# Attention scores of a two-layer hybrid encoder on one core: two stacked 128-row passes a head against three 64-row passes that alternate between two heads

## The chip, the cores and the metric

The kernel runs on one core of one Trainium2 chip. The metric is the device time of one launch in microseconds (us). TensorE (PE in the profile; its weight loads are PEld) does the products and the transposes, VectorE (DVE), ScalarE (ACT) and GpSimd (POOL) the elementwise work, and SyncE (SP) starts most of the DMA transfers.

## What is computed

The reference is an encoder of two layers on 512 tokens of width 1024, in float32. The part that the change touches is the two attention groups of each layer, cut here to what matters (four query heads of 64 channels, two key-value heads, in both groups):

```
proj = h @ w_in[l]
a_q, a_k, a_v, ..., d_q, d_k, d_v = split_columns(proj)
# group A: a block of 128 queries sees the blocks before, at and after it, with ALiBi and a sink
scores = einsum(qb, kw) * 64 ** -0.5 + bias
# group D: queries and keys are RMS-normed and rotated, every query sees all 512 keys
sc = einsum(q_blk, k) * 64 ** -0.5
p = softmax(sc); out = einsum(p, v)
```

Around them stand a gated convolution, a Fourier mixer, an output projection, two layer norms and a squared-ReLU MLP of width 4096, which take most of the time.

## The kernel before, in words

All work is written out by hand for the five engines, with semaphores between them; no planner sets the order. Float32 products are made of fp32r operands: each operand is split into a high part (rounded to fp32r) and a low part (what is left), and a product is three passes, high by high, high by low and low by high (`three`, L455 to L459).

The attention of a layer is 32 units (`unit`, L119): 16 of group A, then 16 of group D. A unit is one query head (j, kv) and one block of 128 queries. Group A has 256 keys in its first and last block and 384 in the two between, group D always 512. Two units that differ only in kv, the key-value head, make a pair (`pair`, L137), 16 pairs a layer: pairs 0, 1, 6 and 7 have 256 keys, pairs 2 to 5 have 384, pairs 8 to 15 have 512.

TensorE goes through the pairs in steps (L743 to L754). In step p it makes the scores of pair p, then the products of the output projection that are put into this step (`side`), then the probabilities times values of pair p - 2 (`take_values`), in every second step a turn of finished heads (`turn_quad`), and the transposes of the probabilities of pair p - 1 (`turn_probs`). Between its scores and its transposes a unit passes over VectorE (`row_maximum`: bias and maximum) and ScalarE (`exponents`).

Scores of one unit are two passes on all 128 array rows (`scores`, L622 to L637). The stationary operand `both` has the high part of the queries in the 64 rows of its head and the low part in the other 64 rows, and the moving operand holds the keys of that head twice, once in each half of the rows. So the pass with the high keys gives high by high and low by high at once, and the second pass, with the low keys, adds high by low and low by low:

```
both = (dq_even, dq_odd)[kv][:, j, q] if in_d else aq[:, kv, j, q]
pe.matmul(dst, both, (dk_hi if in_d else ak_hi)[:, kv, k], start=True, stop=False)
pe.matmul(dst, both, (dk_lo if in_d else ak_lo)[:, kv, k], start=False, stop=True)
```

Even units write bank 0, odd units bank 1. A unit waits until the exponents of the unit two before it are done (`probs`, L631), as they read the same bank.

What this costs elsewhere: the keys are copied twice side by side (ScalarE L961 for group A, VectorE L1423 for group D), turned once for each head (`turn_keys`, L605 to L609, called at L613 and L655, eight transposes each time), and split for each head (ScalarE L1008 and L1028, VectorE L1465 and L1566). The queries of group A are split in quarters, a head's rows at a time, with the low part written to the other half of the rows (ScalarE L969, VectorE L1432). Those of group D are copied to two tiles (ScalarE L1087 and L1088), GpSimd makes the low part (L1840), and two DMA transfers from GpSimd's queue move it to the other half of the rows (L1845, L1846).

Scores of pair 0 stand early, between the two halves of the Fourier transform (L640 to L651). After them TensorE turns the keys of group D, makes the rest of the Fourier mixer (L705) and then `side(0)` (L674, sums of squares), which waits for the first low part of the keys of group D (`k_lo`, L662).

Of the kernel before, what the change touches and what calls it, by code (L numbers as in the profile page):

```python
# [98 lines left out]
    rope_cos=TOK, rope_sin=2 * TOK, qk_roped=2 * TOK, tk_copied=2 * TOK, aq_hi=4, aq_lo=4, bu_copied=2,  # L99
    conv_step=8, conv_out=2, group_square=4, square_added=2, square_sum=2,  # L100
    mix_hi=12, mix_lo=10, fourier_lo=2, square_mean=10, group_rstd=10,
    qk_turned=6, k_hi=4, k_lo=4, dq_copied=2, dq_hi=4, dq_lo=2, dq_moved=32, freq=2, freq_copied=2, mixed=2, sine_copied=2, folded=2, fourier_step=4, fourier_out=2,
# [81 lines left out]
def build(nc, x_in, w_in, cols_in, rows_in, qk_gain_in, rope_in, dist_in, dft_in, head_dft_in, ident_first_in, out):  # L184
    ctx = ExitStack()
    with ctx:
# [44 lines left out]
        dq_odd = share("dq_odd", [P, 2, SEQ], F32R)  # L231
        ak_twice, _ = place("ak_twice", [P, TOK, GROUP], at=rest[0])
        dq = share("dq", [P, 2, SEQ])
        dq_lo, _ = place("dq_lo", [P, 2, SEQ], F32R, at=rest[0] - 4 * 2 * SEQ)
        dk_twice, _ = place("dk_twice", [P, TOK, GROUP], at=rest[0])
        dk_lo = share("dk_lo", [P, 2, SEQ], F32R)
# [11 lines left out]
        dq_even, _ = place("dq_even", [P, 2, SEQ], F32R, at=at_bo)  # L248
        dk_hi, _ = place("dk_hi", [P, 2, SEQ], F32R, at=at_hid + 4 * TOK * (GROUP + P))

        co, _ = place("co", [P, 2, SEQ], F32, at=at_lo + 4 * 4 * SEQ)
        ak_hi, _ = place("ak_hi", [P, 2, SEQ], F32R, at=at_hi + 4 * 6 * SEQ)
        ak_lo, _ = place("ak_lo", [P, 2, SEQ], F32R, at=at_lo + 4 * 6 * SEQ)
# [9 lines left out]
        aq, _ = place("aq", [P, 2, 2, SEQ], F32R, at=at_rows)  # L263
# [54 lines left out]

        def twice(heads):

            return heads.rearrange("p (h d) -> p h d", h=2).unsqueeze(2).to_broadcast([P, 2, 2, HEAD_DIM])
# [129 lines left out]
        def _(pe):  # L451
# [61 lines left out]
            for l in range(DEPTH):  # L513
# [91 lines left out]
                def turn_keys(dst, twice, kv):  # L605

                    for t in range(TOK):
                        last = pe.transpose(dst[:, t * P:(t + 1) * P], twice[:, t, kv * P:(kv + 1) * P], ident)
                    last.then_inc(sems["qk_turned"], 1)  # L609

                wait(pe, l, "bu_copied", 2)
                for kv in range(2):
                    turn_keys(bank[2 + kv], ak_twice, kv)  # L613
                wait(pe, l, "aq_lo", 4)
                for j in range(2):
                    for t in range(TOK):
                        if j == 0:
                            wait(pe, l, "qk_roped", 2 * t + 2)
                        last = pe.transpose(bank[j][:, t * P:(t + 1) * P], qkr[:, t, j * P:(j + 1) * P], ident)
                    last.then_inc(sems["qk_turned"], 1)  # L620

                def scores(u):  # L622
                    in_d, j, kv, qb, k0, k1 = unit(u)
                    if u == 0:
# [246 lines left out]
        def _(act):  # L871
# [71 lines left out]
            with act.Fori(0, DEPTH) as l:  # L943
# [14 lines left out]
                for t in range(TOK):  # L958
                    wait(act, l, "products", 4 + t + 1)
                    act.copy(tk[:, t, :], bank[4 + t][:, 0:GROUP + P]).then_inc(sems["tk_copied"], 1)  # L960
                    act.copy(ak_twice[:, t, :].rearrange("p (h c d) -> p h c d", h=2, c=2),  # L961
                             twice(bank[4 + t][:, GROUP + P:BANK])).then_inc(sems["tk_copied"], 1)
                split(l, 6, 8)
                split(l, 7, 8)
                for j in range(2):
                    wait(act, l, "products", 8 + j + 1)
                    for kv in range(2):
                        own = slice(kv * HEAD_DIM, (kv + 1) * HEAD_DIM)
                        act.activation(aq[own, kv, j, :], bank[j][own, :], ACT.Copy, scale=HEAD_DIM ** -0.5).then_inc(sems["aq_hi"], 1)  # L969
# [36 lines left out]
                for kv in range(2):  # L1006
                    wait(act, l, "qk_turned", kv + 1)
                    act.copy(ak_hi[:, kv, :], bank[2 + kv][:]).then_inc(sems["k_hi"], 1)  # L1008
                wait(act, l, "conv_out", 2)
                square(1, bo[:, 1, :])  # L1010
                for j in range(2):
                    wait(act, l, "qk_turned", 2 + j + 1)
                    act.copy(dq[:, j, :], bank[j][:]).then_inc(sems["dq_copied"], 1)

                def copy_frequencies(ct):
                    wait(act, l, "freq", ct + 1)
                    wait(act, l, "qk_roped", 2 * TOK)
# [8 lines left out]
                wait(act, l, "qk_turned", 6)  # L1026
                for kv in range(2):
                    act.copy(dk_hi[:, kv, :], bank[6 + kv][:]).then_inc(sems["k_hi"], 1)  # L1028
# [39 lines left out]
                for p in range(PAIRS):  # L1068
# [14 lines left out]
                    if p in (2, 4):  # L1083
# [3 lines left out]
                        act.copy(dq_even[:, j, :], dq[:, j, :]).then_inc(sems["dq_hi"], 1)  # L1087
                        act.copy(dq_odd[:, j, :], dq[:, j, :]).then_inc(sems["dq_hi"], 1)  # L1088
# [124 lines left out]
        def _(dve):  # L1213
# [164 lines left out]
            with dve.Fori(0, DEPTH) as l:  # L1378
# [24 lines left out]
                for t in range(TOK):  # L1403
                    heads = qkr[:, t, :].rearrange("p (h d) -> p h d", h=QK_HEADS)
                    wait(dve, l, "qk_unit", t + 1)
                    if t >= 1:
                        wait(dve, l, "qk_roped", 2 * t)
# [5 lines left out]
                    for f in range(2):  # L1413
# [8 lines left out]
                    dve.tensor_tensor(qkr[:, t, 0:GROUP], rope_a[:, 0:GROUP], rope_b[:, 0:GROUP], ALU.add).then_inc(sems["qk_roped"], 1)  # L1422
                    dve.tensor_tensor(dk_twice[:, t, :].rearrange("p (h c d) -> p h c d", h=2, c=2),  # L1423
                                      twice(rope_a[:, GROUP:QK]), twice(rope_b[:, GROUP:QK]), ALU.add).then_inc(sems["qk_roped"], 1)
                split(l, 6)
                split(l, 7)
                for j in range(2):

                    for kv in range(2):
                        own, other = slice(kv * HEAD_DIM, (kv + 1) * HEAD_DIM), slice((1 - kv) * HEAD_DIM, (2 - kv) * HEAD_DIM)  # L1430
                        wait(dve, l, "aq_hi", 2 * j + kv + 1)
                        dve.scalar_tensor_tensor(out=aq[other, kv, j, :], in0=bank[j][own, :], scalar=HEAD_DIM ** -0.5,  # L1432
                                                 in1=aq[own, kv, j, :].bitcast(F32), op0=ALU.mult, op1=ALU.subtract)\
                           .then_inc(sems["aq_lo"], 1)
# [28 lines left out]
                for kv in range(2):  # L1463
                    wait(dve, l, "k_hi", kv + 1)
                    dve.tensor_tensor(ak_lo[:, kv, :], bank[2 + kv][:], ak_hi[:, kv, :].bitcast(F32), ALU.subtract)\  # L1465
                       .then_inc(sems["k_lo"], 1)
# [97 lines left out]
                for kv in range(2):  # L1564
                    wait(dve, l, "k_hi", 2 + kv + 1)
                    dve.tensor_tensor(dk_lo[:, kv, :], bank[6 + kv][:], dk_hi[:, kv, :].bitcast(F32), ALU.subtract)\  # L1566
                       .then_inc(sems["k_lo"], 1)
# [199 lines left out]
        def _(pool):  # L1767
# [48 lines left out]
            with pool.Fori(0, DEPTH) as l:  # L1816
# [15 lines left out]
                for q in range(8):  # L1832
# [11 lines left out]
                    if q == 0:  # L1844
                        pool.dma_start(dq_even[HEAD_DIM:P, :, :], dq_lo[0:HEAD_DIM, :, :]).then_inc(sems["dq_moved"], 16)  # L1845
                        pool.dma_start(dq_odd[0:HEAD_DIM, :, :], dq_lo[HEAD_DIM:P, :, :]).then_inc(sems["dq_moved"], 16)  # L1846
# [126 lines left out]
```

## Time and profile before

| | |
|---|---|
| median of 3 runs | 1066.23 us |
| lowest and highest run | 1065.51 and 1066.37 us |
| profiled execution, span from the first to the last instruction | 1066.1 us |
| mean granted TensorE clock over the span | 0.997 of full speed |
| busy: PE, PEld, DVE, ACT, POOL | 1052.3, 892.5, 776.2, 536.6, 99.0 us |
| instructions on PE | 5249 |

The profile gives the span of the profiled execution and no time beyond it, so its own time is taken as the 1066.1 us. It is one execution; engines overlap, so the busy times add up to more than the span. Ends of products are modelled in the trace, while starts are recorded: the pace of TensorE is read from one start to the next. In the timeline, equal instructions that follow each other stand in one row with their count.

### The profile page before, as it was taken

How to read it: one execution, taken by the hardware profiler on the slowest of the kernel's cores; microseconds unless marked ns; L12 is line 12 of the kernel's file. 1: busy time of each engine (PE TensorE's matmuls, PEld its weight loads, DVE VectorE, ACT ScalarE, POOL GpSimd, SP SyncE). 2: the span in 40 equal slices, each digit the busy share in tenths (PEclk: the TensorE clock that was granted, in tenths of full speed). 3: DMA queues.
4: the chain of work that ended last, by engine and by line, in shares of the span. 5: the costliest groups of instructions: out<-in, count | busy, mean ns of one | idle time of the engine just before them, and what ended most of it. 6: DMA issues, size and time to landing. Idle time of an engine off the chain costs nothing.

```text
span 1066.1 us, 15182 instructions
## 1 busy us (share of the span) xinstructions
PE 1052.3 (99%) x5249; PEld 892.5 (84%) x5249; DVE 776.2 (73%) x1075; ACT 536.6 (50%) x809; POOL 99.0 (9%) x90
## 2 busy tenths in 40 slices
PE   7999999999999999999999999999999999999997
PEld 6888889998888888888888888899888888888885
DVE  7845886878757758758787568777884784785687
ACT  3433666565355355355634247655643642652654
POOL 5200232100000000000002003221000000000003
PEclk9999999999999999999999999999999999999999
DMA  7432023031521420430333410311234134125122
GB/s 289 159 118 79 2 60 120 6 122 40 195 81 39 175 101 23 174 119 38 121 134 147 158 40 21 109 52 48 80 120 156 40 101 175 39 82 194 40 80 79
DMA packets 17378, 105.47 MB, mean 99 GB/s; under 512 B 2016, under 2 KB 2704, under 8 KB 5792
## 3 DMA queue, kind: packets, MB, share of 16 engines
q1 hardware_dynamic: 15984, 98.70, 25.6%
q0 software_dynamic: 1184, 5.86, 1.7%
q8 instruction: 36, 0.59, 0.2%
q14 instruction: 30, 0.25, 0.1%
q10 hardware_dynamic: 144, 0.07, 0.0%
HBM read 101.49 MB, written 2.10 MB: 97 GB/s over the span
## 4 chain that ended last, share of the span: by engine, by line
PE 98%; DMA 1%; DVE 0%; POOL 0%; ACT 0%; DVEq 0%; issue 0%; SPq 0%; POOLq 0%; ACTq 0%
PE bank L457 19%; PE bank L458 18%; PE bank L459 18%; PE bank L798 9%; PE bank L797 9%; PE bank L796 9%; PE bank L739 4%; PE bank L725 2%; PE bank L466 1%; PE bank L636 1%; PE bank L637 1%; PE bank L526 1%; PE bank L533 1%; PE bank L540 1%; DMA w_raw<-in_weights 1%; PE bank L649 1%
## 5 line engine op out<-in xcount | busy, mean ns | idle before, releaser
L457 PE MATMUL bank<-h_hi,w_hi 128*128 128x512 f32 (+1 forms) x688 | 257.8, 375 | 0.0
L458 PE MATMUL bank<-h_lo,w_hi 128*128 128x512 f32 (+1 forms) x688 | 257.5, 374 | 0.0
L459 PE MATMUL bank<-h_hi,w_lo 128*128 128x512 f32 (+1 forms) x688 | 257.4, 374 | 0.0
L796 PE MATMUL bank<-w_hi,hid_hi 128*128 128x512 f32 x448 | 174.4, 389 | 0.0
L798 PE MATMUL bank<-w_hi,hid_lo 128*128 128x512 f32 x448 | 174.3, 389 | 0.0
L797 PE MATMUL bank<-w_lo,hid_hi 128*128 128x512 f32 x448 | 174.3, 389 | 0.0
L1233 DVE TENSOR_TENSOR w_lo<-w_raw,w_hi 128x2048 fp32r<-128x2048 f32 x62 | 141.9, 2288 | 39.2 <-ACT w_hi L912 32.7
L912 ACT CAST w_hi<-w_raw 128x2048 fp32r<-128x2048 f32 x56 | 107.1, 1913 | 85.6 <-PE bank L798 61.5
L457 PEld LDWEIGHTS bank<-h_hi,w_hi 128*128 128x128 f32 x688 | 129.5, 188 | 23.1
L458 PEld LDWEIGHTS bank<-h_lo,w_hi 128*128 128x128 f32 x688 | 129.5, 188 | 23.1
L459 PEld LDWEIGHTS bank<-h_hi,w_lo 128*128 128x128 f32 x688 | 129.5, 188 | 23.1
L1662 DVE TENSOR_TENSOR x<-bank,x 128x512 f32<-128x512 f32 x112 | 75.5, 687 | 48.7 <-PE bank L798 48.7
L798 PEld LDWEIGHTS bank<-w_hi,hid_lo 128*128 128x128 f32 x448 | 84.1, 188 | 17.5
L796 PEld LDWEIGHTS bank<-w_hi,hid_hi 128*128 128x128 f32 x448 | 84.1, 188 | 17.4
L797 PEld LDWEIGHTS bank<-w_lo,hid_hi 128*128 128x128 f32 x448 | 84.1, 188 | 17.4
L1132 ACT ACTIVATE y<-bank 128x512 f32<-128x512 f32 x64 | 38.3, 598 | 113.0 <-PE bank L459 113.0
L1775 POOL DMA_DIRECT2D rows<-in_rows x4 | 2.3, 570 | 582.6 <-DVE hid_lo L1651 582.3
L1636 DVE TENSOR_TENSOR hid_sum<-y 128x256 f32<-128x256 f32 x64 | 24.3, 421 | 43.5 <-ACT y L1134 43.3
L1555 DVE SCALAR_TENSOR_TENSOR x<-bank,group_r,x 128x512 f32<-128x512 f32 x64 | 46.9, 748 | 12.1 <-PE bank L459 11.1
L1651 DVE TENSOR_TENSOR hid_lo<-hid_sum,hid_hi 128x1024 fp32r<-128x1024 f32 x32 | 39.2, 1226 | 22.4 <-ACT hid_hi L1145 22.4
L1252 DVE TENSOR_TENSOR w_raw<-w_third,w_raw 128x2048 f32<-128x2048 f32 x24 | 54.8, 2285 | 0.0
L457 PE MATMUL bank<-w_hi,mix_hi 128*128 128x512 f32 x128 | 50.9, 397 | 0.0
(180 smaller groups left out, 1648.1 us busy)
## 6 DMA issues: line engine op xcount, KB each, us to landing
w_raw<-in_weights SPq DMA_DIRECT2D x63, 1024.0 KB, 4.8
w_third<-in_weights SPq DMA_DIRECT2D x23, 1024.0 KB, 4.7
rows<-in_rows POOLq DMA_DIRECT2D x4, 1024.0 KB, 4.8
w_raw<-in_weights SPq DMA_DIRECT2D x4, 512.0 KB, 9.4
out_h<-x SPq DMA_DIRECT2D x8, 256.0 KB, 2.0
x<-in_x SPq DMA_DIRECT2D x3, 512.0 KB, 10.8
dft<-in_dft SPq DMA_DIRECT2D x2, 512.0 KB, 6.5
qk_gain<-in_qk_gain POOLq DMA_DIRECT2D x3, 192.0 KB, 3.4
```

Source lines behind the costliest of these rows:

```text
L457: pe.matmul(dst, s_hi, m_hi, start=first, stop=False)
L458: pe.matmul(dst, s_hi, m_lo, start=False, stop=False)
L459: return pe.matmul(dst, s_lo, m_hi, start=False, stop=last)
L739: last = pe.matmul(bank[4 + (u // 4) % 2][:, c:c + HEAD_DIM], pT[:, u % 2, i * P:(i + 1) * P], v, start=(i == 0), stop=(i == k1 - k0 - 1))
L796: pe.matmul(bank[dst + t][:], s_hi, m_hi, start=start, stop=False, skip_group_check=goes_on)
L797: pe.matmul(bank[dst + t][:], s_hi, m_lo, start=False, stop=False, skip_group_check=goes_on)
L798: done = pe.matmul(bank[dst + t][:], s_lo, m_hi, start=False, stop=stop, skip_group_check=goes_on)
L912: act.copy(w_hi[:, SLOT[i], :], raw_of(i)).then_inc(sems["w_hi"], 1)
L1233: dve.tensor_tensor(w_lo[:, SLOT[i % CHUNK_OPERANDS], :], raw_of(i), w_hi[:, SLOT[i % CHUNK_OPERANDS], :].bitcast(F32), ALU.subtract).then ...
L1252: dve.tensor_tensor(dst, a, b, ALU.subtract).then_inc(sems["w_sum"], 1)
L1555: dve.scalar_tensor_tensor(out=xs, in0=b[:], scalar=group_r[:, g, t:t + 1], in1=xs, op0=ALU.mult, op1=ALU.add)\
L1662: dve.tensor_tensor(xs, bank[dst + t][:], xs, ALU.add).then_inc(sems["added"], 1)
```

## The change

The two heads of a pair are scored together, each in the 64 array rows of its key-value head, with the three ordinary passes. The passes of the two heads alternate. Keys are held once, with head 0 in rows 0 to 63 and head 1 in rows 64 to 127, so that one turn and one split serve both heads. The moves of the low queries go away, and before its first pass a pair waits for the exponents of both units of the pair before.

```diff
-                for kv in range(2):
-                    turn_keys(bank[2 + kv], ak_twice, kv)
-                wait(pe, l, "aq_lo", 4)
+                turn_keys(bank[2], ak)
+                wait(pe, l, "aq_lo", 2)
...
-                def scores(u):
-                    in_d, j, kv, qb, k0, k1 = unit(u)
+                def scores(p):
+
+                    in_d, j, _, qb, k0, k1 = unit(2 * p)
...
+                    if p == PAIRS // 2:
                         wait(pe, l, "k_lo", 2)
-                        wait(pe, l, "dq_copied", 2)
-                    if u == 16:
-                        wait(pe, l, "k_lo", 4)
-                        wait(pe, l, "dq_moved", 32)
-                    if u >= 2:
-                        wait(pe, l, "probs", u - 1)
+                        wait(pe, l, "dq_lo", 2)
+                    if p >= 1:
+                        wait(pe, l, "probs", 2 * p)
                     q, k = slice(qb * P, (qb + 1) * P), slice(k0 * P, k1 * P)
-
-                    both = (dq_even, dq_odd)[kv][:, j, q] if in_d else aq[:, kv, j, q]
-                    dst = bank[u % 2][:, 0:(k1 - k0) * P]
-                    pe.matmul(dst, both, (dk_hi if in_d else ak_hi)[:, kv, k], start=True, stop=False)
-                    pe.matmul(dst, both, (dk_lo if in_d else ak_lo)[:, kv, k], start=False, stop=True).then_inc(sems["scores"], 1)
+                    q_hi, q_lo, k_hi, k_lo = (dq_hi, dq_lo, dk_hi, dk_lo) if in_d else (aq_hi, aq_lo, ak_hi, ak_lo)
+                    for n, (s, m) in enumerate(((q_hi, k_hi), (q_hi, k_lo), (q_lo, k_hi))):
+                        for kv in range(2):
+                            own = slice(kv * HEAD_DIM, (kv + 1) * HEAD_DIM)
+                            done = pe.matmul(bank[kv][:, 0:(k1 - k0) * P], s[own, j, q], m[own, k], start=n == 0, stop=n == 2)
+                            if n == 2:
+                                done.then_inc(sems["scores"], 1)
...
                     if ct == 1:
                         scores(0)
-                        scores(1)
...
-                for kv in range(2):
-                    turn_keys(bank[6 + kv], dk_twice, kv)
+                turn_keys(bank[7], qkr[:, :, GROUP:QK])
...
                     if k < 2:
-                        wait(pe, l, "k_lo", 2 + k + 1)
+                        wait(pe, l, "k_lo", 2)
...
-                    for u in pair(p):
-                        if u >= 2:
-                            scores(u)
+                    if p >= 1:
+                        scores(p)
```

ScalarE: the copy of the keys of group A is 128 instead of 256 wide, the high queries of group A are two instructions of 128 rows instead of four of 64, the high keys are one copy a group instead of two, and the high queries of group D one copy for each j instead of two. VectorE: the rotated queries and keys are one addition for each 128 tokens instead of two, the low queries of group A two instructions instead of four, the low keys one a group instead of two. GpSimd:

```diff
-                            wait(pool, l, "dq_hi", 2 * j + 2)
-                            pool.tensor_tensor(dq_lo[:, j, :], dq[:, j, :], dq_even[:, j, :].bitcast(F32), ALU.subtract).then_inc(sems["dq_lo"], 1)
-                        wait(pool, l, "dq_lo", 2)
+                            wait(pool, l, "dq_hi", j + 1)
+                            pool.tensor_tensor(dq_lo[:, j, :], dq[:, j, :], dq_hi[:, j, :].bitcast(F32), ALU.subtract).then_inc(sems["dq_lo"], 1)
...
-                        pool.dma_start(dq_even[HEAD_DIM:P, :, :], dq_lo[0:HEAD_DIM, :, :]).then_inc(sems["dq_moved"], 16)
-                        pool.dma_start(dq_odd[0:HEAD_DIM, :, :], dq_lo[HEAD_DIM:P, :, :]).then_inc(sems["dq_moved"], 16)
```

## Rows read from the trace of the kernel before

**Rows 1.** The page: busy time by engine, and the chain that ended last.
```profile
PE 1052.3 (99%) x5249; PEld 892.5 (84%) x5249; DVE 776.2 (73%) x1075; ACT 536.6 (50%) x809; POOL 99.0 (9%) x90
...
PE 98%; DMA 1%; DVE 0%; POOL 0%; ACT 0%; DVEq 0%; issue 0%; SPq 0%; POOLq 0%; ACTq 0%
```

**Rows 2.** Stretch of layer 0's attention: PE, PEld, DVE, ACT, POOL busy, clock, DMA.
```profile
100.00:200.00 100.00, 100.00 (x655) 90.42 (x654) 77.81 (x176) 62.47 (x163) 25.46 (x22) 1.00 0.16 54
```

**Rows 3.** Timeline of TensorE, group D, pairs 12 and 13: start, duration, instruction.
```profile
173.24 0.48 PE L636 MATMUL bank<-dk_hi,dq_even 128*128 128x512 f32 x1
173.56 0.39 PE L637 MATMUL bank<-dk_lo,dq_even 128*128 128x512 f32 x1
173.79 0.40 PE L636 MATMUL bank<-dk_hi,dq_odd 128*128 128x512 f32 x1
...
174.26 1.89 PE L739 MATMUL bank<-dv,pT 128*128 128x64 f32 x16
175.99 0.39 PE L715 MATMUL bank<-ident_first,head_out 128*128 128x128 f32 x2
176.21 1.04 PE L725 MATMUL bank<-ident_first,stage 128*128 128x128 f32 x8
177.00 0.48 PE L636 MATMUL bank<-dk_hi,dq_even 128*128 128x512 f32 x1
```

**Rows 4.** Timeline of TensorE, group A: pairs 0, 1, 2, 4, 6.
```profile
105.77 0.41 PE L636 MATMUL bank<-ak_hi,aq 128*128 128x256 f32 x1
...
106.37 1.89 PE L649 MATMUL bank<-dft,folded 128*128 128x256 f32 x8
...
114.41 0.28 PE L636 MATMUL bank<-ak_hi,aq 128*128 128x256 f32 x1
...
114.88 0.40 PE L457 MATMUL bank<-w_hi,mix_hi 128*128 128x512 f32 x1
...
117.63 0.60 PE L725 MATMUL bank<-ident_first,stage 128*128 128x128 f32 x4
117.99 0.42 PE L636 MATMUL bank<-ak_hi,aq 128*128 128x384 f32 x1
...
118.81 0.39 PE L457 MATMUL bank<-w_hi,mix_hi 128*128 128x512 f32 x1
...
128.63 0.42 PE L636 MATMUL bank<-ak_hi,aq 128*128 128x384 f32 x1
...
129.41 0.39 PE L457 MATMUL bank<-w_hi,mix_hi 128*128 128x512 f32 x1
...
139.64 0.36 PE L636 MATMUL bank<-ak_hi,aq 128*128 128x256 f32 x1
...
140.20 0.39 PE L457 MATMUL bank<-w_hi,mix_hi 128*128 128x512 f32 x1
```

**Rows 5.** Timeline of TensorE: turn of group A's keys, what follows, and side(0).
```profile
102.43 1.03 PE L608 MATMUL bank<-ident_first,ak_twice 128*128 128x128 f32 x8
103.30 1.04 PE L619 MATMUL bank<-ident_first,qkr 128*128 128x128 f32 x8
...
110.76 0.95 PE L674 MATMUL bank<-ones,sqg 128*128 128x1 f32 x8
```

**Rows 6.** Timeline of VectorE: first after pair 0's scores, group D's low keys, pair 12.
```profile
106.34 0.42 DVE L1521 SCALAR_TENSOR_TENSOR stage<-dist,bank 128x256 f32<-128x256 f32 x1 [1.37 <-PE bank L637]
...
109.80 1.29 DVE L1566 TENSOR_TENSOR dk_lo<-bank,dk_hi 128x512 fp32r<-128x512 f32 x2
...
173.99 0.69 DVE L1530 TENSOR_REDUCE mx<-bank 128x1 f32<-128x512 f32 x1 [0.71 <-PE bank L637]
```

**Rows 7.** Timeline of ScalarE: end of the exponents of units 3, 11 and 25.
```profile
118.11 0.19 ACT L1001 ACTIVATION_READ_ACCUMULATOR stage<-stage,neg_mx 128x1 f32 x1
...
139.32 0.19 ACT L1001 ACTIVATION_READ_ACCUMULATOR stage<-stage,neg_mx 128x1 f32 x1
...
176.38 0.19 ACT L995 ACTIVATION_READ_ACCUMULATOR stage<-bank,neg_mx 128x1 f32 x1
```

More of the change, by code:

```diff
@@ L98 @@
     qk_gain=TOK, qk_square=TOK, dv_copied=TOK, qk_sum=TOK, qk_eps=TOK, qk_rstd=1, qk_unit=TOK,
[L99 removed]
+    rope_cos=TOK, rope_sin=2 * TOK, qk_roped=TOK, tk_copied=2 * TOK, aq_hi=2, aq_lo=2, bu_copied=2,
     conv_step=8, conv_out=2, group_square=4, square_added=2, square_sum=2,
     mix_hi=12, mix_lo=10, fourier_lo=2, square_mean=10, group_rstd=10,
[L102 removed]
+    qk_turned=4, k_hi=2, k_lo=2, dq_copied=2, dq_hi=2, dq_lo=2, freq=2, freq_copied=2, mixed=2, sine_copied=2, folded=2, fourier_step=4, fourier_out=2,
     scores=UNITS, biased=16, row_max=UNITS, neg_max=UNITS, sink_exp=16, probs=UNITS, denom=4,
@@ L230, in build @@
         dv = share("dv", [P, TOK, P])
-        dq_odd = share("dq_odd", [P, 2, SEQ], F32R)
-        ak_twice, _ = place("ak_twice", [P, TOK, GROUP], at=rest[0])
+        ak, _ = place("ak", [P, TOK, P], at=rest[0])
         dq = share("dq", [P, 2, SEQ])
         dq_lo, _ = place("dq_lo", [P, 2, SEQ], F32R, at=rest[0] - 4 * 2 * SEQ)
-        dk_twice, _ = place("dk_twice", [P, TOK, GROUP], at=rest[0])
-        dk_lo = share("dk_lo", [P, 2, SEQ], F32R)
+        dk_lo = share("dk_lo", [P, SEQ], F32R)
         pT = share("pT", [P, 2, BANK])
@@ L246, in build @@
         bo = share("bo", [P, 2, SEQ])
-        dq_even, _ = place("dq_even", [P, 2, SEQ], F32R, at=at_bo)
-        dk_hi, _ = place("dk_hi", [P, 2, SEQ], F32R, at=at_hid + 4 * TOK * (GROUP + P))
+        dq_hi, _ = place("dq_hi", [P, 2, SEQ], F32R, at=at_bo)
+        dk_hi, _ = place("dk_hi", [P, SEQ], F32R, at=at_hid + 4 * TOK * (GROUP + P))
         co, _ = place("co", [P, 2, SEQ], F32, at=at_lo + 4 * 4 * SEQ)
-        ak_hi, _ = place("ak_hi", [P, 2, SEQ], F32R, at=at_hi + 4 * 6 * SEQ)
-        ak_lo, _ = place("ak_lo", [P, 2, SEQ], F32R, at=at_lo + 4 * 6 * SEQ)
+        ak_hi, _ = place("ak_hi", [P, SEQ], F32R, at=at_hi + 4 * 6 * SEQ)
+        ak_lo, _ = place("ak_lo", [P, SEQ], F32R, at=at_lo + 4 * 6 * SEQ)
         sqg, _ = place("sqg", [P, 2, SEQ], F32, at=at_y)
@@ L262, in build @@
         rows, at_rows = place("rows", [P, 2 * D_MODEL])
-        aq, _ = place("aq", [P, 2, 2, SEQ], F32R, at=at_rows)
+        aq_hi, _ = place("aq_hi", [P, 2, SEQ], F32R, at=at_rows)
+        aq_lo, _ = place("aq_lo", [P, 2, SEQ], F32R, at=at_rows + 4 * 2 * SEQ)
         hid_sum, _ = place("hid_sum", [P, 4, HALF_TOK], F32, at=at_rows)
@@ L603, in _, with turn_keys @@
                     last.then_inc(sems["products"], 1)
-                def turn_keys(dst, twice, kv):
+                def turn_keys(dst, keys):
                     for t in range(TOK):
-                        last = pe.transpose(dst[:, t * P:(t + 1) * P], twice[:, t, kv * P:(kv + 1) * P], ident)
+                        last = pe.transpose(dst[:, t * P:(t + 1) * P], keys[:, t, :], ident)
                     last.then_inc(sems["qk_turned"], 1)
                 wait(pe, l, "bu_copied", 2)
-                for kv in range(2):
-                    turn_keys(bank[2 + kv], ak_twice, kv)
-                wait(pe, l, "aq_lo", 4)
+                turn_keys(bank[2], ak)
+                wait(pe, l, "aq_lo", 2)
                 for j in range(2):
@@ L617, in _ @@
                         if j == 0:
[L618 removed]
+                            wait(pe, l, "qk_roped", t + 1)
                         last = pe.transpose(bank[j][:, t * P:(t + 1) * P], qkr[:, t, j * P:(j + 1) * P], ident)
                     last.then_inc(sems["qk_turned"], 1)
[L622 to L637 removed]
+                def scores(p):
+                    in_d, j, _, qb, k0, k1 = unit(2 * p)
+                    if p == 0:
+                        wait(pe, l, "k_lo", 1)
+                        wait(pe, l, "dq_copied", 2)
+                    if p == PAIRS // 2:
+                        wait(pe, l, "k_lo", 2)
+                        wait(pe, l, "dq_lo", 2)
+                    if p >= 1:
+                        wait(pe, l, "probs", 2 * p)
+                    q, k = slice(qb * P, (qb + 1) * P), slice(k0 * P, k1 * P)
+                    q_hi, q_lo, k_hi, k_lo = (dq_hi, dq_lo, dk_hi, dk_lo) if in_d else (aq_hi, aq_lo, ak_hi, ak_lo)
[5 more added lines that the diff above has]
+                                done.then_inc(sems["scores"], 1)
                 pe.wait_ge(const_landed, l * 64 + 64)
@@ L960, in _ @@
                     act.copy(tk[:, t, :], bank[4 + t][:, 0:GROUP + P]).then_inc(sems["tk_copied"], 1)
-                    act.copy(ak_twice[:, t, :].rearrange("p (h c d) -> p h c d", h=2, c=2),
-                             twice(bank[4 + t][:, GROUP + P:BANK])).then_inc(sems["tk_copied"], 1)
+                    act.copy(ak[:, t, :], bank[4 + t][:, GROUP + P:BANK]).then_inc(sems["tk_copied"], 1)
                 split(l, 6, 8)
@@ L966, in _ @@
                     wait(act, l, "products", 8 + j + 1)
-                    for kv in range(2):
-                        own = slice(kv * HEAD_DIM, (kv + 1) * HEAD_DIM)
-                        act.activation(aq[own, kv, j, :], bank[j][own, :], ACT.Copy, scale=HEAD_DIM ** -0.5).then_inc(sems["aq_hi"], 1)
+                    act.activation(aq_hi[:, j, :], bank[j][:], ACT.Copy, scale=HEAD_DIM ** -0.5).then_inc(sems["aq_hi"], 1)
                 split(l, 8, 10)
@@ L1005, in _ @@
                 square(0, bo[:, 0, :])
-                for kv in range(2):
-                    wait(act, l, "qk_turned", kv + 1)
-                    act.copy(ak_hi[:, kv, :], bank[2 + kv][:]).then_inc(sems["k_hi"], 1)
+                wait(act, l, "qk_turned", 1)
+                act.copy(ak_hi[:], bank[2][:]).then_inc(sems["k_hi"], 1)
                 wait(act, l, "conv_out", 2)
@@ L1011, in _ @@
                 for j in range(2):
-                    wait(act, l, "qk_turned", 2 + j + 1)
+                    wait(act, l, "qk_turned", 1 + j + 1)
                     act.copy(dq[:, j, :], bank[j][:]).then_inc(sems["dq_copied"], 1)
@@ L1016, in copy_frequencies @@
                     wait(act, l, "freq", ct + 1)
-                    wait(act, l, "qk_roped", 2 * TOK)
+                    wait(act, l, "qk_roped", TOK)
                     act.copy(freq[:, ct, :], bank[4 + ct][:]).then_inc(sems["freq_copied"], 1)
@@ L1025, in _ @@
                 copy_frequencies(1)
-                wait(act, l, "qk_turned", 6)
-                for kv in range(2):
-                    act.copy(dk_hi[:, kv, :], bank[6 + kv][:]).then_inc(sems["k_hi"], 1)
+                wait(act, l, "qk_turned", 4)
+                act.copy(dk_hi[:], bank[7][:]).then_inc(sems["k_hi"], 1)
                 exponents(1)
@@ L1086, in _ @@
                         wait(act, l, "dq_copied", j + 1)
-                        act.copy(dq_even[:, j, :], dq[:, j, :]).then_inc(sems["dq_hi"], 1)
-                        act.copy(dq_odd[:, j, :], dq[:, j, :]).then_inc(sems["dq_hi"], 1)
+                        act.copy(dq_hi[:, j, :], dq[:, j, :]).then_inc(sems["dq_hi"], 1)
                     if p in (3, 5):
@@ L1406, in _ @@
                     if t >= 1:
-                        wait(dve, l, "qk_roped", 2 * t)
+                        wait(dve, l, "qk_roped", t)
                     dve.tensor_tensor(rope_a[:].rearrange("p (h d) -> p h d", h=QK_HEADS), heads,
@@ L1427, in _ @@
                 for j in range(2):
[L1429 to L1434, printed above, removed]
+                    wait(dve, l, "aq_hi", j + 1)
+                    dve.scalar_tensor_tensor(out=aq_lo[:, j, :], in0=bank[j][:], scalar=HEAD_DIM ** -0.5,
+                                             in1=aq_hi[:, j, :].bitcast(F32), op0=ALU.mult, op1=ALU.subtract)\
+                       .then_inc(sems["aq_lo"], 1)
                 split(l, 8)
@@ L1462, in _ @@
                     dve.tensor_tensor(bo[:, j, :], bank[6 + j][:], bo[:, j, :], ALU.mult).then_inc(sems["conv_out"], 1)
[L1463 to L1466, printed above, removed]
+                wait(dve, l, "k_hi", 1)
+                dve.tensor_tensor(ak_lo[:], bank[2][:], ak_hi[:].bitcast(F32), ALU.subtract).then_inc(sems["k_lo"], 1)
                 def mix_low(g, j, src):
@@ L1562, in side @@
                                     variance(t, l * 6 + (8 + 2 * t + 2), first_of_layer(l, t))
[L1564 to L1567, printed above, removed]
+                wait(dve, l, "k_hi", 2)
+                dve.tensor_tensor(dk_lo[:], bank[7][:], dk_hi[:].bitcast(F32), ALU.subtract).then_inc(sems["k_lo"], 1)
                 side(0)
```

7 lines of the change are left out of this document (1 added, 6 removed).

## The prediction, made before the changed kernel was run

> **What bounds the kernel now.** I read the page first: TensorE is busy for 1052.3 of 1066.1 us, and 98% of the chain that ended last is TensorE's own work [rows 1]. Then the stretches: through the attention of a layer TensorE is busy for 100.00 of 100 us at a granted clock of 1.00, the 2.4 GHz level, while VectorE has 77.81 and ScalarE 62.47 [rows 2]. So a microsecond taken out of TensorE's order is a microsecond of the end, unless a wait takes its place, and work taken from the other engines is worth nothing by itself. Last the timeline, start to start, since the ends of products are modelled. A pass over 512 keys takes 0.23 (173.56 to 173.79); the first pass behind transposes takes 0.32, so that step from one kind of work to the other costs 0.09; a pair of group D takes 1.02 (173.24 to 174.26) [rows 3]. A pair with 384 keys takes 0.78, which less 0.09 is 0.173 a pass; one with 256 behind transposes 0.56, or 0.118 a pass; pair 1, behind other products, 0.47 without a step; pair 0 takes 0.60, 0.13 over its four passes [rows 4]. Layer 1 repeats this rhythm, so I work out one layer and double it.
>
> **The change part by part: the score passes.** A pair has four passes now and six afterwards, each on half of the array rows. No row shows a product on 64 rows, so two alternating passes are bounded from both sides: 0.23 for the two together if they run side by side, 0.46 if each takes its own turn; less than one pass is excluded, as each streams all 512 keys. I take 0.23: the two read disjoint halves of the same 128 partitions that one pass of now reads in 0.23 [rows 3], hold their weights in disjoint rows, and write different banks. The page "TensorE: Matmul & The Clock Gate" of the Trainium skill (Part 3, Packing small matmuls) says that products in different row groups run at the same time and gives 3.07 times for four of 32 rows at 512 columns; by it the sum would be at the lower end, and no run here shows it.
>
> Next the weight loads, six a pair instead of four. Where loads set the pace, 16 products of 64 columns take 1.73 (174.26 to 175.99), 0.108 each [rows 3]. Bounds: nothing more, if loads for one half run beside those for the other, or 0.108 one after another. I take the first, for the reason of the passes; the second is a rival.
>
> Then the step into and out of the 64-row passes. Behind transposes the way in is paid already. The way out, free now, and the way in for pair 1, are priced by the nearest row, the step behind transposes, 0.09 [rows 3]. Bounds: 0, as from products of values to transposes; and 0.20, if the engine empties, since VectorE begins at 173.99, 0.20 after the last keys of unit 24 went in at 173.79 [rows 3, 6].
>
> A pair of group D becomes 0.09 + 3 x 0.23 + 0.09 = 0.87 from 1.02: eight give -1.20. Pairs 3 to 5: 0.09 + 0.52 + 0.09 = 0.70 from 0.78, together -0.24. Pair 2: 0.70 from 0.82 (117.99 to 118.81), -0.12. Pairs 6 and 7: 0.53 from 0.56, -0.06. Pair 1: 0.53 from 0.47, +0.06. Pair 0: one pass less and one step more, -0.03 [rows 4]. Sum: -1.59 a layer.
>
> **The turns.** Eight transposes take 0.87, 0.109 each [rows 5]; of 16 a layer eight go: -0.87.
>
> **The waits that this uncovers.** Two, both on TensorE, with everything of the step queued behind them.
>
> - Pair 2. It now starts when the exponents of unit 3 are done, at 118.11 + 0.19 = 118.30 [rows 7]; before, only its second unit waited for that, and pair 2 began at 117.99 [rows 4]. VectorE's way to unit 3 goes through additions that wait for products ended at 114.41, so 118.30 stands. TensorE would arrive at 114.41 + 0.53 + 3.11 (114.88 to 117.99) = 118.05. New wait: 0.25.
> - side(0). It waits for the low keys of group D, 109.80 + half of 1.29 = 110.45, on VectorE behind everything from 106.34 on, which began 0.57 after pair 0 (105.77) [rows 4, 6]. After the change unit 0 ends a pass later, so this is 0.57 + 0.12 + 4.11 = 4.80 after pair 0's start. TensorE took 4.99 to side(0) (110.76) [rows 4, 5] and would take 4.99 - 0.44 - 0.03 = 4.52. New wait: 0.28, so most of the second turn's 0.44 is given back.
>
> The same look at the tightest other pairs: pair 13 starts at 177.00, unit 25's exponents end at 176.57 [rows 3, 7]; scores done a pass later make that 176.80, and TensorE is there 0.15 earlier, 176.85. Pair 6: 139.64 - 0.08 against 139.51 [rows 4, 7]. Both hold by 0.05. Waits: +0.53.
>
> **What costs nothing.** ScalarE's and VectorE's narrower copies, splits and additions, GpSimd's two DMA issues and their transfers leave; all stand beside a TensorE without a gap [rows 2], and their results come earlier than now. The dropped wait of GpSimd lets nothing start that TensorE is short of. If TensorE were to wait for these engines, their savings would count, which is why the first turn keeps its 0.44: the one copy less on ScalarE brings the queries of group D forward as much as TensorE moves.
>
> **Sum.** -1.59 - 0.87 + 0.53 = -1.93 a layer, -3.9 for two: 1066.1 - 3.9 = 1062.2 for the profiled execution. The median of the runs, 1066.23, lies 0.1 above that execution's span, so I predict 1062.4. With steps for nothing: 17 x 0.09 = 1.53 less, and the waits 0.27 longer, -3.2 a layer: 1059.8.
>
> **Rivals.**
>
> - *The passes take turns.* TensorE works on one product at a time, as every pair of starts in the trace would allow too. Group D: +0.45 x 8 = 3.6; 384 keys: 3 x 0.35 + 0.31; 256: 4 x 0.23; together 5.9. Less 0.87 for the turns, plus waits of 0.08 and 0.25: +5.4 a layer, 1077; with a step of 0.09 out of each pair 1080. For it: no row shows two products at once. Against: nothing that two such passes need is shared. It decides where two alternating passes take more than about 0.28: a layer has 48 rounds of two passes, 39 if those with fewer keys count by their keys, and 0.05 more in each eats the 1.93. This is the one on the other side, chance 0.24.
> - *The engine empties at each change of the array's shape.* 0.20 more on the way in and out of each pair, 0.40 x 16 = 6.4 a layer; the late TensorE then meets no wait at pair 2 and a shorter one at side(0), -0.45. That is -1.93 + 5.95 = +4.0 a layer, 1074. For it: the way out of transposes already shows a price; against: that price is 0.09, and the way into them shows none. Chance 0.12. The page "TensorEngine Tiling (Array Packing)" (Tiling Modes, Key Properties) has this as a rule, that changing the tiling mode drains the engine; it speaks against this change, which changes the mode 32 times a layer, and the trace, which has one mode only, can't say how much a drain costs.
> - *Loads go one after another*, 0.108 apart [rows 3]. Group D hardly feels it (0.98, -0.3 for eight), but with 384 keys six loads bind (0.89, +0.40 for four), and with 256 far more (0.84: +0.56 for pairs 6 and 7, +0.37 and +0.28 for pairs 1 and 0). +1.3, less 0.87, plus a wait of 0.16 at side(0): +0.6 a layer, 1067.4. Chance 0.14.
>
> **How the numbers follow.** A measurement of this kernel can tell about 0.2%, 2.1 us, from no change. My forecast has 0.50; its own range, 1059.8 to 1064.5, lies mostly below 1064.1, so 0.45 of it is faster and 0.05 the same. Loads in a row: 0.02 faster, 0.07 the same, 0.05 slower. Emptying: 0.11 slower, 0.01 the same. Taking turns: 0.24 slower. Faster 0.47, same 0.13, slower 0.40. Both signs hold much, so the range reaches from 1059.8 over the other cases to 1077.2, leaving out some 0.05 below and the dearer half of the turns above.
>
> **What would show it.** In the changed timeline the starts of a D pair's passes should come two by two, the twos 0.23 apart, and the next product 0.87 after the first; starts evenly 0.23 apart and 1.4 for a pair are the first rival; twos 0.23 apart with 0.2 or more around them the second; with 256 keys a pair of 0.84 the third. Eight transposes fewer a layer; pair 2 starting just behind unit 3's exponents; side(0) behind the low keys. I am wrong in the main point if a D pair takes longer than 1.02.

## The result and the profile after

The changed kernel takes 1072.41 us (median of 4 runs, 1071.9 to 1073.41) against 1066.25 for the kernel before: a ratio of 1.0061, 95% interval 1.0049 to 1.0073. It is slower by 6.2 us, where 3.8 less was forecast; the time lies inside the range, but on the other side of the kernel before. The profiled execution spans 1071.6 us.

The page, busy time by engine and the chain that ended last, as in [rows 1]:

```profile
PE 1057.8 (99%) x5297; PEld 885.1 (83%) x5297; DVE 769.7 (72%) x1059; ACT 529.5 (49%) x797; POOL 96.8 (9%) x86
...
PE 97%; POOL 1%; DMA 1%; ACT 1%; issue 0%; DVEq 0%; SPq 0%; DVE 0%; POOLq 0%; ACTq 0%
```

TensorE still bounds the kernel. The other engines did get their savings (DVE 776.2 to 769.7, ACT 536.6 to 529.5), but the time does not show them: the sum of TensorE's terms alone, further below, comes within 0.1 a layer of the measured loss. "Busy" can't show what was lost: 99% stands on both pages.

The timeline of TensorE in group D, one pair with the transposes ahead and the products behind it, to set against [rows 3]:

```profile
156.28 0.60 PE L720 MATMUL bank<-ident_first,stage 128*128 128x128 f32 x4
156.81 0.50 PE L632 MATMUL bank<-dk_hi,dq_hi 64*128 64x512 f32 x2
157.15 0.40 PE L632 MATMUL bank<-dk_lo,dq_hi 64*128 64x512 f32 x2
157.38 0.40 PE L632 MATMUL bank<-dk_hi,dq_lo 64*128 64x512 f32 x2
157.72 0.50 PE L452 MATMUL bank<-w_hi,mix_hi 128*128 128x512 f32 x1
158.05 0.40 PE L453 MATMUL bank<-w_lo,mix_hi 128*128 128x512 f32 x1
158.29 0.39 PE L454 MATMUL bank<-w_hi,mix_lo 128*128 128x512 f32 x1
```

Read it from start to start. "x2" on one row is the two heads' passes at the same moment, and the second round takes 0.23 (157.15 to 157.38): two passes on 64 rows cost what one on 128 cost. The losses stand around the rounds:

- In front: four transposes take 0.36 (117.63 to 117.99 in [rows 4]), so the scores could start at 156.64. They start at 156.81: 0.17. The first round takes 0.34, 0.02 more than the 0.32 behind transposes in [rows 3].
- Behind: the third round takes 0.34 until the next product starts, 0.11 more than a round, and that product takes 0.33 until the one behind it, 0.10 more than the 0.23 of its like.

Together 0.40 a pair for one round of 0.23 saved. The weight loads (PEld) show what happens at the two ends. First one load of the kernel before, then those of the pair above:

```profile
173.57 0.19 PEld L636 LDWEIGHTS bank<-dk_hi,dq_odd 128*128 128x128 f32 x1
```

```profile
156.81 0.19 PEld L632 LDWEIGHTS bank<-dk_hi,dq_hi 64*128 64x128 f32 x2 [0.17 <-issue]
...
157.16 0.19 PEld L632 LDWEIGHTS bank<-dk_hi,dq_lo 64*128 64x128 f32 x2
157.71 0.19 PEld L452 LDWEIGHTS bank<-w_hi,mix_hi 128*128 128x128 f32 x1 [0.37 <-issue]
```

A load normally starts ahead, beside the product before its own: 173.57 for the pass at 173.79, and inside the stretch 157.16 for the round at 157.38. Where the height changes it does not: the loads at 156.81 and 157.71 start together with their own products, after 0.17 and 0.37 without a load. So at both changes of height no load of the new kind is taken ahead.

The same rows in group A, pair 1, which stands between dense products and had no step before [rows 4]:

```profile
113.73 0.39 PE L454 MATMUL bank<-w_hi,mix_lo 128*128 128x512 f32 x1
114.05 0.38 PE L632 MATMUL bank<-ak_hi,aq_hi 64*128 64x256 f32 x2
114.28 0.28 PE L632 MATMUL bank<-ak_lo,aq_hi 64*128 64x256 f32 x2
114.39 0.28 PE L632 MATMUL bank<-ak_hi,aq_lo 64*128 64x256 f32 x2
114.60 0.50 PE L452 MATMUL bank<-w_hi,mix_hi 128*128 128x512 f32 x1
114.94 0.40 PE L453 MATMUL bank<-w_lo,mix_hi 128*128 128x512 f32 x1
```

A round of 256 keys takes 0.11 (114.28 to 114.39), although it loads two sets of weights and a load alone sets a pace of 0.108 [rows 3]: the loads of the two halves run side by side too.

The forecast wait at side(0), in the timeline of TensorE and that of VectorE, to set against [rows 5, 6]:

```profile
105.42 0.39 PE L632 MATMUL bank<-ak_hi,aq_hi 64*128 64x256 f32 x2
...
108.24 1.95 PE L700 MATMUL bank<-freq,head_dft 128*128 128x129 f32 x16
110.21 1.05 PE L669 MATMUL bank<-ones,sqg 128*128 128x1 f32 x8
111.12 0.48 PE L452 MATMUL bank<-w_hi,mix_hi 128*128 128x512 f32 x1
```

```profile
106.08 0.42 DVE L1502 SCALAR_TENSOR_TENSOR stage<-dist,bank 128x256 f32<-128x256 f32 x1 [1.84 <-PE bank L632]
...
109.47 0.68 DVE L1546 TENSOR_TENSOR dk_lo<-bank,dk_hi 128x512 fp32r<-128x512 f32 x1
```

The 16 products of L700 would end at 108.24 + 1.79 = 110.03 (their pace in the run with two turns, below), but side(0) starts at 110.21, just behind the low keys (109.47 + 0.68 = 110.15): 0.18, and its eight products then take 0.91 (110.21 to 111.12) instead of 0.81, so 0.28 in all.

For the experiments one length is sharper than the time of a run, whose start moves by a microsecond or two with the first transfers: the way of a layer from the turn of group A's keys to the first MLP product of 256 columns, read from TensorE's starts. It repeats to 0.07 or better between the two layers of every run.

| kernel | median us | ratio to before, 95% | way of layer 0, layer 1 |
|---|---|---|---|
| before | 1066.25 | | 103.16, 103.17 |
| after | 1072.41 | 1.0061 (1.0049 to 1.0073) | 106.06, 106.06 |
| tiny128 | 1073.54 | 1.0072 (1.0055 to 1.0089) | 106.75, 106.76 |
| tiny64 | 1081.82 | 1.0155 (1.0139 to 1.0172) | 111.33, 111.33 |
| thin128 | 1069.43 | 1.0031 (1.0019 to 1.0042) | 104.90, 104.90 |
| thin64 | 1079.71 | 1.0128 (1.0111 to 1.0145) | 110.05, 110.05 |
| thin_halves | 1079.16 | 1.0125 (1.0104 to 1.0145) | 109.74, 109.78 |
| in_a_row | 1072.08 | 1.0058 (1.0041 to 1.0075) | 106.12, 106.14 |
| one_head | 1071.55 | 1.0050 (1.0033 to 1.0066) | 105.91, 105.91 |
| fourth_pass | 1077.96 | 1.0110 (1.0093 to 1.0127) | 109.05, 109.12 |
| wait_by_unit | 1071.68 | 1.0051 (1.0035 to 1.0068) | 106.03, 106.05 |
| two_pairs | 1071.45 | 1.0050 (1.0036 to 1.0063) | 105.80, 105.77 |
| last_two | 1071.20 | 1.0047 (1.0031 to 1.0064) | 105.66, 105.66 |
| dk_turn_twice | 1072.16 | 1.0055 (1.0042 to 1.0069) | 106.18, 106.16 |

Two layers of +2.90 make 5.8 of the 6.2 us; the rest is within the interval.

### The profile page after: what moved, and what is told of

Its sections match the earlier page's. It is cut to its first block, busy times and chain, and to the rows that moved or that the text cites. A ratio compares the mean times of both kernels' runs of the same rounds, so it can differ in the third digit from the quotient of the medians.

```text
span 1071.6 us, 15246 instructions
## 1 busy us (share of the span) xinstructions
PE 1057.8 (99%) x5297; PEld 885.1 (83%) x5297; DVE 769.7 (72%) x1059; ACT 529.5 (49%) x797; POOL 96.8 (9%) x86
## 4 chain that ended last, share of the span: by engine, by line
PE 97%; POOL 1%; DMA 1%; ACT 1%; issue 0%; DVEq 0%; SPq 0%; DVE 0%; POOLq 0%; ACTq 0%
PE bank L452 19%; PE bank L454 18%; PE bank L453 18%; PE bank L792 9%; PE bank L791 9%; PE bank L790 9%; PE bank L734 4%; PE bank L632 2%; PE bank L720 2%; PE bank L461 1%; PE bank L521 1%; PE bank L528 1%; PE bank L535 1%; POOL x L1841 1%; PE bank L645 1%; DMA w_raw<-in_weights 1%
## 5 line engine op out<-in xcount | busy, mean ns | idle before, releaser
L452 PE MATMUL bank<-w_hi,mix_hi 128*128 128x512 f32 x128 | 53.7, 420 | 0.0
```

Source lines behind the costliest of these rows:

```text
L452: pe.matmul(dst, s_hi, m_hi, start=first, stop=False)
```

## The experiments

**Is it the change of shape?** Theory: each stretch of 64-row products among 128-row ones costs a fixed price at its two ends. Rivals: the six loads and passes, the two heads at once, or the joint wait for both units.

tiny128 and tiny64, on the kernel before; for tiny64 the rows are `0:HEAD_DIM`:

```diff
                     dst = bank[u % 2][:, 0:(k1 - k0) * P]
+                    if u % 2 == 0:
+                        pe.matmul(dst[:, 0:1], ident[0:P, :], ones[0:P, :], start=True, stop=True)
```

> The kernel before with one tiny product of 128 rows and one column put ahead of each pair's scores, 32 in all, whose result the scores overwrite. It is the control: 0.10 each at the pace of such products behind one another, about +3.3 us, and by every theory the same.

> The same tiny product, but on 64 rows. If TensorE empties at each change between 128 and 64 rows, some 0.2 on the way in and 0.2 on the way out come on top of the control: 0.45 to 0.5 each, +14 to +16 us over the kernel before. If the price in the changed kernel comes from its six loads and passes, from the two heads or from the joint wait, this costs what the control costs, about +3.3 us.

The control missed: +7.6 us, not 3.3. In the timeline it stands as two products (x2), which cost 0.22 a pair (3.58 a layer) where I had taken 0.10 for one, and it puts plain float32 between fp32r products. Against it the 64-row form costs 111.33 - 106.75 = 4.58 a layer, 0.29 each: it goes the theory's way, but on a poor control. So a second pair, with the scores' own operands and type.

thin128 and thin64, on the kernel before; for thin64 the rows are `0:HEAD_DIM`:

```diff
+                    if u % 2 == 0:
+                        pe.matmul(dst[:, 0:HEAD_DIM], both[0:P, :], (dk_hi if in_d else ak_hi)[0:P, kv, k][:, 0:HEAD_DIM], start=True, stop=True)
```

> The kernel before with one product more ahead of each pair's scores, of the scores' own operands and type, 128 rows and 64 columns, overwritten by the scores. A better control than the tiny one, which ran as two products of another type. 0.11 each at the pace of loads, 32 in all: +3.5 us over the kernel before, by every theory.

> The same product on rows 0 to 63 alone. If the price belongs to the change of shape, it meets the whole of it, 0.40 on the way in and out together on top of the control: 0.5 each, +16 us over the kernel before. If only part of it belongs to the change and the rest to two heads at once, it lies between, 0.25 each on top, +12. If none, +3.5 us.

thin128 costs 1.74 a layer, 0.109 each, as forecast. thin64 costs 6.89, 0.43 each, 0.32 more than its control: +13.5 us over the kernel before, where 16 was forecast. Timelines of TensorE, thin128 first:

```profile
158.63 1.04 PE L727 MATMUL bank<-ident_first,stage 128*128 128x128 f32 x8
159.43 0.28 PE L637 MATMUL bank<-dk_hi,dq_even 128*128 128x64 f32 x1
159.54 0.48 PE L638 MATMUL bank<-dk_hi,dq_even 128*128 128x512 f32 x1
159.86 0.39 PE L639 MATMUL bank<-dk_lo,dq_even 128*128 128x512 f32 x1
```

```profile
156.48 0.60 PE L727 MATMUL bank<-ident_first,stage 128*128 128x128 f32 x4
157.01 0.29 PE L637 MATMUL bank<-dk_hi,dq_even 64*128 64x64 f32 x1
157.23 0.50 PE L638 MATMUL bank<-dk_hi,dq_even 128*128 128x512 f32 x1
157.57 0.39 PE L639 MATMUL bank<-dk_lo,dq_even 128*128 128x512 f32 x1
```

One short product on half of the rows shows the marks of the changed kernel: 0.17 in front (156.48 + 0.36 = 156.84 to 157.01), then 0.22 instead of 0.11 to the next start, 0.11 again, and 0.34 for the pass behind. The last is nearly the same in the control, 0.32, as it is for a pass right behind transposes [rows 3]. So the control already holds the slow pass that makes 0.10 of the changed kernel's way out, which is why this pair differs by 0.32 and not by 0.40. The price needs neither two heads nor six passes.

thin_halves: as thin64, but one thin product in each half of the rows, each to its own bank, behind the joint wait.

```diff
+                    if u % 2 == 0:
+                        for half in range(2):
+                            rows = slice(half * HEAD_DIM, (half + 1) * HEAD_DIM)
+                            pe.matmul(bank[half][:, 0:HEAD_DIM], both[rows, :], (dk_hi if in_d else ak_hi)[rows, kv, k][:, 0:HEAD_DIM], start=True, stop=True)
```

> The kernel before with two thin products ahead of each pair's scores, one in each half of the rows, and the joint wait that this needs. If the price is one for the stretch, whatever stands in it, the layer's way is that of one thin product on 64 rows, 110.05, to 0.1 or so. If each 64-row product pays, it doubles over the kernel before, 103.16 + 2 x 6.89 - 1.74 or about 115.

109.76, no more than with one: the price is one for the stretch. (It is 0.3 less than thin64, 0.02 a stretch; the cause of that stays open.)

**Is it by stretch?** last_two, on the changed kernel: the scores of pair 7 go to columns 256 to 511 of the banks of pair 6, right behind them, and VectorE waits for both pairs before it reads.

```diff
+def score_column(p):
+    return 2 * P if p == 7 else 0
...
-                    if p >= 1:
-                        scores(p)
+                    if p >= 1 and p != 7:
+                        scores(p)
+                    if p == 6:
+                        scores(7)
```

> The changed kernel with the scores of pairs 6 and 7 alone in one stretch: one stretch fewer a layer, at a place where no wait stands close behind. If a stretch costs 0.40, a layer's way from the turn of group A's keys to the first products of the MLP, 106.06 in the changed kernel and the same to 0.03 in both layers, becomes 105.66, and the time 0.8 less. If the price goes by pair, it stays at 106.06.

105.66 in both layers, the number forecast: 0.40 less for one stretch less, with the same products. The timeline of TensorE shows six rounds with nothing between the third and the fourth:

```profile
139.33 0.39 PE L637 MATMUL bank<-ak_hi,aq_hi 64*128 64x256 f32 x2
139.56 0.28 PE L637 MATMUL bank<-ak_lo,aq_hi 64*128 64x256 f32 x2
139.67 0.28 PE L637 MATMUL bank<-ak_hi,aq_lo 64*128 64x256 f32 x2
139.79 0.29 PE L637 MATMUL bank<-ak_hi,aq_hi 64*128 64x256 f32 x2
139.91 0.28 PE L637 MATMUL bank<-ak_lo,aq_hi 64*128 64x256 f32 x2
140.03 0.28 PE L637 MATMUL bank<-ak_hi,aq_lo 64*128 64x256 f32 x2
```

two_pairs does the same for pairs 0 and 1 as well, with VectorE waiting for both of them too:

```diff
+    return 2 * P if p in (1, 7) else 0
...
                         scores(0)
+                        scores(1)
```

> The changed kernel with the scores of pairs 0 and 1 in one stretch, and those of pairs 6 and 7 (256 keys, so both fit one bank): same products, two stretches fewer a layer, four in all. If each stretch costs 0.40, 1.6 us come back, 1070.8. If the price goes by pass or by pair, nothing, 1072.4.

Here only 0.27 a layer came back, less than with one stretch fewer. The timelines of TensorE, VectorE and ScalarE say where most of the rest went:

```profile
103.72 0.39 PE L637 MATMUL bank<-ak_hi,aq_hi 64*128 64x256 f32 x2
...
115.37 0.60 PE L726 MATMUL bank<-ident_first,stage 128*128 128x128 f32 x4
116.53 0.44 PE L637 MATMUL bank<-ak_hi,aq_hi 64*128 64x384 f32 x2 [0.56 <-ACT stage L1000]
```

```profile
104.77 0.42 DVE L1510 SCALAR_TENSOR_TENSOR stage<-dist,bank 128x256 f32<-128x256 f32 x1 [2.23 <-PE bank L637]
```

```profile
116.29 0.19 ACT L1000 ACTIVATION_READ_ACCUMULATOR stage<-stage,neg_mx 128x1 f32 x1
```

Pair 2 stands at the exponents of unit 3, the wait that I had forecast for the change itself. It could start at 115.37 + 0.36 + 0.17 = 115.90 and starts at 116.53, 0.63 later. Two things make this wait. With pair 1 out of the way TensorE comes there earlier; and the edit itself makes the exponents later. VectorE begins 1.05 after pair 0's first pass (103.72 to 104.77) instead of 0.66 (105.42 to 106.08 in the changed kernel), and the exponents of unit 3 end 12.76 after that pass (at 116.48) instead of 12.43 (at 117.85): 0.33 of the 0.63. Two stretches of 0.40 less 0.63 leave 0.17 where 0.27 came back, so this run does not measure the price; last_two does.

fourth_pass, on the changed kernel: low by low as a fourth pass, `stop` and the semaphore moved to it.

```diff
-                    for n, (s, m) in enumerate(((q_hi, k_hi), (q_hi, k_lo), (q_lo, k_hi))):
+                    for n, (s, m) in enumerate(((q_hi, k_hi), (q_hi, k_lo), (q_lo, k_hi), (q_lo, k_lo))):
```

> The changed kernel with a fourth pass a head, low by low. If a stretch costs a fixed 0.40 and each round of two passes 0.23 at 512 keys, one round more in 16 pairs (13 of full length) a layer is 13 x 0.23 x 2 = +6.0 us over the changed kernel, 1078.4, and the steps around the pairs stay as they are. If the price belongs to each pass, the steps grow by a third, 0.13 x 32, +10 us, 1082.

1077.96, and 3.0 a layer, which is 13 x 0.23: a round costs its passes, the steps do not grow with it.

**Do the two heads run side by side?** one_head, on the changed kernel, leaves out the first two passes of head 1:

```diff
+                            if kv == 1 and n < 2:
+                                continue
...
+                            done = pe.matmul(..., start=n == 2 * kv, stop=n == 2)
```

> The changed kernel without the first two passes of the second head (its scores are low queries by high keys alone). If the passes of the two heads truly run side by side, these 64 products cost nothing and the time stays at 1072 within 0.1%. If they shared TensorE's time in any part, up to 0.23 for each full pass would come back, 1072 - 12 = 1060.

105.91 against 106.06: leaving out 64 passes, 6.0 us a layer if they were paid for, gives 0.15. They are all but free. Its timeline of TensorE shows more:

```profile
155.68 0.50 PE L634 MATMUL bank<-dk_hi,dq_hi 64*128 64x512 f32 x1
155.69 0.50 PE L634 MATMUL bank<-dk_hi,dq_lo 64*128 64x512 f32 x1
156.02 0.40 PE L634 MATMUL bank<-dk_lo,dq_hi 64*128 64x512 f32 x1
156.26 0.39 PE L634 MATMUL bank<-dk_hi,dq_lo 64*128 64x512 f32 x1
```

Head 1's only pass, low queries by high keys, is the last in the program, and it starts beside head 0's first (155.69), ahead of head 0's other two.

in_a_row, on the changed kernel: the same passes, ordered by head.

```diff
-                    for n, (s, m) in enumerate(((q_hi, k_hi), (q_hi, k_lo), (q_lo, k_hi))):
-                        for kv in range(2):
+                    for kv in range(2):
+                        for n, (s, m) in enumerate(((q_hi, k_hi), (q_hi, k_lo), (q_lo, k_hi))):
```

> The changed kernel with the three passes of one head and then the three of the other, same work. If products of the two halves run side by side only when they stand next to each other in the order, just the third pass of the first head and the first of the second still do, five rounds for three: 2 x 0.23 x 13 full-length pairs a layer, some +12 us over the changed kernel, 1084. If TensorE runs past the order by itself, no change, 1072.

No change: 106.13. In the timeline of TensorE the rounds still come in twos, though head 1's first pass now stands three places behind head 0's:

```profile
154.46 0.51 PE L632 MATMUL bank<-dk_hi,dq_hi 64*128 64x512 f32 x2
154.80 0.40 PE L632 MATMUL bank<-dk_lo,dq_hi 64*128 64x512 f32 x2
155.04 0.40 PE L632 MATMUL bank<-dk_hi,dq_lo 64*128 64x512 f32 x2
```

**Is it the joint wait?** wait_by_unit, on the changed kernel:

```diff
-                    if p >= 1:
-                        wait(pe, l, "probs", 2 * p)
...
+                            if p >= 1 and n == 0:
+                                wait(pe, l, "probs", 2 * p - 1 + kv)
```

> The changed kernel with each head's first pass waiting for the exponents of its own bank alone, as before the change. If the 0.17 ahead of each pair is the engine emptying, no change within 0.1%, 1072. If it is the joint wait for both units, up to 0.17 x 32 = 5.4 us come back, 1067.

106.04: the joint wait costs 0.02 a layer. The 0.17 in front is not it.

**Does side(0) take the second turn's gain?** dk_turn_twice, on the changed kernel:

```diff
+                for t in range(TOK):
+                    pe.transpose(bank[6][:, t * P:(t + 1) * P], qkr[:, t, GROUP:QK], ident)
                 turn_keys(bank[7], qkr[:, :, GROUP:QK])
```

> The changed kernel with the keys of group D turned twice, four transposes more a layer, the second result unused. They take 0.44 a layer; if side(0) waits for VectorE as forecast, they fill that wait of some 0.2 to 0.3, so the time grows by 0.15 to 0.25 a layer, 1072.8, and side(0) begins without a gap. If nothing waits there, 0.44 a layer, 1073.3.

The way grows by 0.11 of the 0.44, and the gap is gone; the timeline of TensorE:

```profile
106.26 0.60 PE L603 MATMUL bank<-ident_first,qkr 128*128 128x128 f32 x4
106.69 1.95 PE L702 MATMUL bank<-freq,head_dft 128*128 128x129 f32 x16
108.48 0.95 PE L671 MATMUL bank<-ones,sqg 128*128 128x1 f32 x8
```

The median, 1072.16, can't tell 0.1 us a layer; this verdict rests on the starts.

## Why the prediction was wrong

**The bound.** Right: TensorE has no slack before, and after it only the gap at side(0); the sum below needs no term for the 6.5 us less of VectorE's work.

**The score passes.** Right. The lower end was taken for two alternating passes, 0.23, and they take 0.23; the loads of the two halves cost nothing more; the rivals that passes or loads go one after another are out. fourth_pass and one_head show it from both sides. The Trainium skill's page "TensorE: Matmul & The Clock Gate" (Part 3, Packing small matmuls) says that products in different row groups run at the same time; the trace agrees for two of 64 rows, at 0.23 for both.

**The step into and out of the 64-row passes.** This is the step that failed: the term stood in the sum, but its size was wrong, and the row that it was taken from prices something else. I took nothing for the way in and 0.09 for the way out, by the row of a product behind transposes. It is 0.19 in and 0.21 out, 0.40, which last_two measures at 0.40 and thin64, over a control that already has the slow pass behind it, at 0.32. A layer: 16 x 0.40 = 6.4 where the forecast had 17 x 0.09 = 1.5. The row that I called nearest was not near: it is a step between two kinds of work on the same 128 rows. It is hardly a price even there: eight transposes take 0.79 up to a first pass (176.21 to 177.00 [rows 3]) but 0.87 up to other transposes [rows 5], so that pass starts 0.08 early, and the 0.09 only makes this up. The upper bound that I had worked out, 0.20 at each end for an engine that empties, was the value. This was my second rival, at a chance of 0.12 and 1074; it came out dearer than the 1072.41 measured mainly because it put the 0.40 on top of the 0.09 that stood in the sum. The page "TensorEngine Tiling (Array Packing)" of the Trainium skill (Tiling Modes, Key Properties) has this as a rule, that a change of the tiling mode drains the engine; the traces agree, with no load taken ahead at either end and 0.40 for in and out together.

**The turns and the waits.** Eight transposes left, -0.87. side(0) gave 0.28 of it back, for the reason forecast, the low keys; that the size is the forecast 0.28 is in part luck, as the wait itself is 0.18 and the other 0.10, the slower products behind it, was not in the forecast. The wait at pair 2 did not come. Counted from pair 0's first pass, the exponents of unit 3 end after 12.43 (117.85; forecast 118.30 - 105.77 = 12.53), but the dearer steps bring pair 2's first pass to 12.61 (118.03, 0.17 behind its transposes; forecast 118.05 - 105.77 = 12.28). The timelines of TensorE and ScalarE:

```profile
117.50 0.60 PE L720 MATMUL bank<-ident_first,stage 128*128 128x128 f32 x4
118.03 0.44 PE L632 MATMUL bank<-ak_hi,aq_hi 64*128 64x384 f32 x2
```

```profile
117.66 0.19 ACT L992 ACTIVATION_READ_ACCUMULATOR stage<-stage,neg_mx 128x1 f32 x1
```

In two_pairs, where TensorE comes there earlier, it does wait: 0.33 of the 0.63 is made by that edit, and the other 0.30 is a wait that the larger loss covers in the changed kernel.

**The sum, redone with the measured step.** Rounds saved: 8 x 0.23 + 4 x 0.173 + 4 x 0.117 = 3.0. Turns 0.87. Stretches +6.4, side(0) +0.28: +2.8 a layer, measured +2.90.

No version came out that beats the kernel before: a stretch of one pair loses 0.40 - 0.23 even at 512 keys, and putting two pairs of group D in one needs two more banks, which this kernel does not have free. That was reckoned, not tried.

## What to carry to other kernels

Two products on halves of the array's rows do run for the price of one, but a stretch of them among full-height products paid 0.40 us at its ends here, so count the stretches and not only the passes: at 512 columns a stretch must save two rounds of 0.23 to pay. Before such a rewrite, put one thin half-height product at each place where a stretch would stand, beside a full-height control of the same type; that measures most of the price without the rewrite (0.32 of the 0.40 here, as the control already held the slow pass behind it). And when a cost has a far upper bound with a stated mechanism behind it, the row that looks nearest is no evidence against it unless it changes the same thing.

## What the runs showed of the hardware that I had not expected

- Passes on different halves of the rows do not need to alternate in the program. Ordered by head, three and three, they still ran two by two, and the way of a layer was 106.13 against 106.06. In one_head the last pass in the program started beside the first, at 155.69 and 155.68. The page "TensorE: Matmul & The Clock Gate" of the Trainium skill (Part 3, The mechanism) has products start and end strictly in program order; in these two runs products of the second half started beside earlier ones of the first, and the measurement decides.
- The price of a change of height is paid by one product of 64 columns as by six passes of 512: 0.40 us a stretch in the changed kernel, and 0.29 (tiny64) to 0.32 (thin64) over controls that hold part of it.
